# The first overflow block of a mixture of experts as a thirty-third pass of the experts' loop

## What was changed

The loop gets NX = 33 passes. Pass 32 takes overflow block 0: its tokens are found in pass 21 on VectorE (`dve_over_hot`, the same operations as in the conditional block, factored out), its indices are made with the tables of the loop, and its six loads take the expert's number from a register that SyncE reads once the list is made. The conditional blocks start at 1. Pass 32 always runs, also where no expert has overflow.

```diff
+NX = NE + 1
...
-    for e in range(NE + 1):
+    for e in range(NX + 1):
         if e < NE:
             for q in range(4):
                 rows8(("e", e, q), io["exp_w_up"][e], q)
-        if e:
+        elif e < NX:
+            items.extend((("e", e, q), None) for q in range(4))
+        if 0 < e <= NE:
             for q in range(2):
                 rows8(("e", e - 1, 4 + q), io["exp_w_down"][e - 1], q)
+        elif e:
+            items.extend((("e", e - 1, 4 + q), None) for q in range(2))
...
+    def over_rows(x, q):
+
+        w = io["exp_w_up"] if q < 4 else io["exp_w_down"]
+        w = w[bass.ds(x, 1), :, :].rearrange("a (p r) n -> p (a r n)", p=128)
+        return w[:, 4096 * (q % 4):4096 * (q % 4) + 4096]
+
+    def sp_item(e, n, who=None):
         key, parts = items[n]
         if n >= NSLOT:
             for x in spent[items[n - NSLOT][0]]:
                 e.wait_ge(*on(*x))
-        for dst, src in parts(wslot[n % NSLOT]):
+        slot = wslot[n % NSLOT]
+        for dst, src in parts(slot) if parts else [(slot[:, :], over_rows(who, key[2]))]:
             e.dma_start(dst, src).then_inc(up(*came(key), by=16), 16)
...
-    NP = 12 * NE
+    NP = 12 * NX
...
+    OVER_AT = 21
...
     def new_tables(e):
+        if e == OVER_AT:
+            return [NE]
...
-                ins = mm(e, b[:, 2 * c:2 * c + 2], hot[n % 2][:, blk_(blk)], vals[:, blk, n, :], blk == 0, blk == 3)
+                h, r = (hot[n % 2], vals[:, blk, n, :]) if n < NE else (ms[1], ms[0][:, 296 + 2 * blk:298 + 2 * blk])
+                ins = mm(e, b[:, 2 * c:2 * c + 2], h[:, blk_(blk)], r, blk == 0, blk == 3)
...
-        for n in range(NE):
+        for n in range(NX):
             pe_up(e, n)
-            if n + 1 < NE:
+            if n + 1 < NX:
                 pe_turn_x(e, n + 1)
             if n:
                 pe_down(e, n - 1)
             pe_turn_h(e, n)
-        pe_down(e, NE - 1)
+        pe_down(e, NX - 1)
         pe_overflow(e)
...
-            for ob in range(NOV):
+            for ob in range(1, NOV):
                 within.enter_context(e.If(nov > ob))
...
     def dve_hot(e, n):
+        if n == NE:
+            e.wait_ge(*on("m.tab", NE - 1))
+            ts(e, selb[:, 32:33], C("pmod")[0:96, :], ovl[0:96, 0:1], ALU.is_equal).then_inc(v.up(), 1)
+            dve_over_hot(e, 0, v).then_inc(up("m.hot", NE), 1)
+            return
...
         if stop != "mixer":
-            for n in range(n0, n1):
+            e_x = index[("e", NE, 0)]
+            for n in range(n0, e_x):
                 sp_item(e, n)
+            e.wait_ge(*on("m.ovi"))
+            who = e.value_load(ovi[0:1, 0:1], min_val=0, max_val=NE - 1)
+            for n in range(e_x, n1):
+                sp_item(e, n, who if sems.final else 0)
             sp_overflow(e)
```

More of the change, by code:

```diff
@@ L296, in came @@
         return f"w{index[key] % NSLOT}", key
-    def sp_item(e, n):
+    def over_rows(x, q):
[3 more added lines that the diff above has]
+    def sp_item(e, n, who=None):
         key, parts = items[n]
@@ L1134, in program @@
     ovi = sb("ovi", [1, 32], I32, stack=arena)
-    idx = sb("idx", [128, 64], U32, stack=arena)
+    idx = sb("idx", [128, 2 * NX], U32, stack=arena)
     idxo = sb("idxo", [128, 2], U32, stack=arena)
@@ L1176, in down_at @@
     def down_at(e):
-        return up_at(e + 1) + 8 if e + 1 < NE else NP - 4
+        return up_at(e + 1) + 8 if e + 1 < NX else NP - 4
     def piece_key(n):
@@ L1338, in pe_combine @@
         e.wait_ge(*on("m.gmT"))
-        e.wait_ge(*on("m.oA", NE - 1))
+        e.wait_ge(*on("m.oA", NX - 1))
         for f in range(8):
@@ L1461, in act_moe @@
                     up("m.hh", 2 * n + hf), 1)
-        act_down(e, NE - 1)
+        act_down(e, NX - 1)
         act_overflow(e)
-        e.wait_ge(*on("og", NE - 1))
+        e.wait_ge(*on("og", NX - 1))
         for blk in range(NB):
@@ L1469, in act_down @@
     def act_down(e, n):
-        for pc in range(1, 5 if n < NE - 1 else 1):
+        for pc in range(1, 5 if n < NX - 1 else 1):
             act_piece(e, down_at(n) + pc + 3)
@@ L1526, in dve_turn_x @@
             dve_low(e, xs[:, 1024 * hf:1024 * hf + 1024], pm.at(("x", 2 * n + hf)), "m.xh", "m.xl", 2 * n + hf)
-    def dve_hot(e, n):
+    def dve_over_hot(e, ob, w):
+        q, q2 = ms[0], ms[1]
+        sel = q[:, 0:32]
+        ts(e, sel, io32, ovl[:, ob:ob + 1], ALU.is_equal).then_inc(w.up(), 1)
+        p4 = q[:, 32:160].rearrange("p (n e) -> p n e", n=NB)
+        r4 = q[:, 160:288].rearrange("p (n e) -> p n e", n=NB)
+        pr_ = q[:, 296:304].rearrange("p (n a) -> p n a", a=2)
+        e.wait_ge(*w.last())
+        tt(e, p4, posm[:, :, :], bcm(sel, NB, 32), ALU.mult).then_inc(w.up(), 1)
+        tt(e, r4, vals[:, :, :, 1], bcm(sel, NB, 32), ALU.mult).then_inc(w.up(), 1)
+        e.wait_ge(*w.last())
+        red(e, q[:, 288:292], p4, ALU.add).then_inc(w.up(), 1)
+        e.wait_ge(*w.last())
+        ts(e, q[:, 288:292], q[:, 288:292], ovl[:, 16 + ob:17 + ob], ALU.subtract).then_inc(w.up(), 1)
+        red(e, pr_[:, :, 1], r4, ALU.add).then_inc(w.up(), 1)
+        e.tensor_copy(pr_[:, :, 0], C("tok")).then_inc(w.up(), 1)
+        e.wait_ge(*w.last())
+        for blk in range(NB):
+            ins = ts(e, q2[:, blk_(blk)], C("iota"), q[:, 288 + blk:289 + blk], ALU.is_equal)
+        return ins
+    def dve_hot(e, n):
+        if n == NE:
[3 more added lines that the diff above has]
+            return
         if n >= 2:
@@ L1700, in dve_moe @@
                 dve_overflow_list(e, LIST_AT.index(n))
-        dve_down(e, NE - 1)
+        dve_down(e, NX - 1)
         dve_overflow(e)
@@ L1716, in dve_down @@
     def dve_down(e, n):
-        for pc in range(5 if n < NE - 1 else 0):
+        for pc in range(5 if n < NX - 1 else 0):
             dve_piece(e, down_at(n) + pc + 3)
@@ L1724, in dve_overflow @@
         e.wait_ge(*on("m.pc", NP - 1))
-        e.wait_ge(*on("og", NE - 1))
+        e.wait_ge(*on("og", NX - 1))
         with ExitStack() as within:
-            for ob in range(NOV):
+            for ob in range(1, NOV):
                 within.enter_context(e.If(nov > ob))
[L1729 to L1747, removed]
+                dve_over_hot(e, ob, ov).then_inc(up("o.hot", ob), 1)
                 e.wait_ge(*on("o.tab", ob))
@@ L1772, in pool_gather @@
     def pool_gather(e, n):
-        e.wait_ge(*on("m.idx", 7 if n < 8 else n | 1))
+        e.wait_ge(*on("m.idx", 7 if n < 8 else min(n | 1, NE)))
         if n >= 2:
@@ L1806, in pool_moe @@
         pool_gather(e, 1)
-        for n in range(NE):
+        for n in range(NX):
             for pc in range(8):
                 pool_piece(e, up_at(n) + pc + 3)
-            if n + 2 < NE:
+            if n + 2 < NX:
                 pool_gather(e, n + 2)
@@ L1813, in pool_moe @@
                 pool_down(e, n - 1)
-        pool_down(e, NE - 1)
+        pool_down(e, NX - 1)
         pool_overflow(e)
-        e.wait_ge(*on("og", NE - 1))
+        e.wait_ge(*on("og", NX - 1))
         e.wait_ge(*on("m.pc", NP - 1))
@@ L1856, in sp_overflow @@
                 for q in range(6):
-                    w = io["exp_w_up"] if q < 4 else io["exp_w_down"]
-                    w = w[bass.ds(x, 1), :, :].rearrange("a (p r) n -> p (a r n)", p=128)
-                    w = w[:, 4096 * (q % 4):4096 * (q % 4) + 4096]
+                    w = over_rows(x, q)
                     if q >= NSLOT:
@@ L1862, in sp_overflow @@
                         e.wait_ge(*on(*o_lo(ob, 2 * q - 5)))
-                    elif ob == 0:
+                    elif ob == 1:
                         for y in spent[items[index[(0, "sbq")] + q - NSLOT][0]]:
```

## The computation

```python
logits = (xt @ router_w + router_b).astype(jnp.float32)
top_vals, top_idx = lax.top_k(logits, TOP_K)
...
```

## The kernel as it stood

| | before |
|---|---|
| time, median of 3 (us) | 3308.01 (3302.04 to 3313.21) |
| profiled execution: own time / span (us) | 3306.96 / 3305.1 |
| TensorE busy | 2940.3 us (89%) |
| VectorE busy | 2074.5 us (63%) |
| ScalarE busy | 1459.2 us (44%) |
| GpSimd busy | 796.6 us (24%) |
| DMA moved | 584.34 MB |
| chain that ended last | TensorE 51%, VectorE 27%, DMA 9%, waiting for issue 7%, ScalarE 5% |

### One profiled run, no edit

The page is one execution under the profiler, slowest core; times in us unless marked ns, Lnnn a source line. Parts: engine busy times, 40 slices in busy tenths (PEclk is TensorE's granted clock), DMA queues, the critical chain, the costliest instruction groups (busy, mean ns, idle before and its releaser), DMA issues.

```text
span 3305.1 us, 34598 instructions
## 1 busy us (share of the span) xinstructions
PE 2940.3 (89%) x13127; PEld 2209.2 (67%) x13127; DVE 2074.5 (63%) x2916; ACT 1459.2 (44%) x1836; POOL 796.6 (24%) x267
## 2 busy tenths in 40 slices
PE   3996888599999999999999776978899989799998
PEld 1445664578777777877777555756676767566776
DVE  4236642679999899999888654465445335644443
ACT  1134231267776766677667432343333233323331
POOL 0202500144454455445454210000000200000002
PEclk7996559599999999999999878978999999789999
DMA  6222201278988888888989644111110321210111
GB/s 234 77 90 77 77 26 71 83 297 362 366 344 347 358 339 324 354 356 349 361 354 364 253 179 154 65 52 51 52 52 26 124 83 63 77 44 34 52 51 51
DMA packets 105630, 584.34 MB, mean 177 GB/s; under 512 B 7825, under 2 KB 19089, under 8 KB 78449
## 3 DMA queue, kind: packets, MB, share of 16 engines
q1 hardware_dynamic: 91952, 531.91, 41.5%
q0 software_dynamic: 11888, 41.30, 3.4%
q10 hardware_dynamic: 1616, 8.82, 0.7%
HBM read 565.23 MB, written 25.69 MB: 179 GB/s over the span
## 4 chain that ended last, share of the span: by engine, by line
PE 51%; DVE 27%; DMA 9%; issue 7%; ACT 5%; POOL 0%; ACTq 0%; DVEq 0%; SPq 0%; POOLq 0%
PE ps L149 49%; DVE t_wl L153 12%; DMA t_w<-in_exp_w_down 7%; DVE t_ms L157 2%; ACT t_wh L169 2%; DVE t_xt L153 2%; PE ps L2074 1%; DVE t_a L161 1%; DVE t_ac L153 1%; DVE t_s L2673 1%; DMA t_yl<-yrd 1%; ACT t_s L169 1%; ACT L169 1%; DVE t_ms L161 1%; ACT t_a L169 1%
## 5 line engine op out<-in xcount | busy, mean ns | idle before, releaser
L149 PE MATMUL ps<-t_wh,t_xt 128*128 128x512 f32 x3168 | 1027.7, 401 | 30.5 <-DVE t_wl L153 21.0
L169 ACT ACTIVATE t_wh<-t_w 128x2048 fp32r<-128x2048 f32 x396 | 748.5, 1919 | 317.0 <-PE ps L149 124.8
L153 DVE TENSOR_TENSOR t_wl<-t_w,t_wh 128x2048 fp32r<-128x2048 f32 x330 | 781.8, 2420 | 123.9 <-ACT t_wh L169 123.6
L149 PEld LDWEIGHTS ps<-t_wh,t_xt 128*128 128x128 f32 x3168 | 601.3, 190 | 190.8 <-DVE t_wl L153 37.8
L149 PE MATMUL ps<-t_wl,t_xt 128*128 128x512 f32 x1584 | 628.5, 397 | 0.0
L153 POOL TENSOR_TENSOR t_wl<-t_w,t_wh 128x2048 fp32r<-128x2048 f32 x66 | 349.8, 5300 | 383.1 <-ACT t_wh L169 383.1
L149 PE MATMUL ps<-t_hh,t_ph 128*128 128x512 f32 x800 | 330.4, 413 | 28.7 <-DVE t_hl L153 22.5
L149 PEld LDWEIGHTS ps<-t_wl,t_xt 128*128 128x128 f32 x1584 | 300.7, 190 | 71.0
L153 POOL TENSOR_TENSOR t_pl<-t_w,t_ph 128x1024 fp32r<-128x1024 f32 (+1 forms) x32 | 75.9, 2373 | 1128.1 <-ACT t_ph L169 1128.1
L149 PE MATMUL ps<-t_hl,t_ph 128*128 128x512 f32 x800 | 322.1, 403 | 0.0
L149 PE MATMUL ps<-t_hh,t_pl 128*128 128x512 f32 x800 | 321.6, 402 | 0.0
(11 more groups left out here) (377 smaller groups left out, 4045.2 us busy)
## 6 DMA issues: line engine op xcount, KB each, us to landing
t_w<-in_exp_w_up SPq DMA_DIRECT2D x132, 2048.0 KB, 8.4
t_w<-in_exp_w_down SPq DMA_DIRECT2D x66, 2048.0 KB, 9.2
t_w<-in_w_in SPq DMA_DIRECT2D x27, 2048.0 KB, 7.7
t_w<-in_ada_w SPq DMA_DIRECT2D x12, 2048.0 KB, 8.0
t_w<-in_w_out SPq DMA_DIRECT2D x6, 2048.0 KB, 7.6
t_yl<-yrd POOLq DMA_DIRECT2D x8, 1024.0 KB, 16.0
t_w<-in_cmp_w SPq DMA_DIRECT2D x4, 2048.0 KB, 7.8
xd<-t_xT ACTq DMA_DIRECT2D x2, 2048.0 KB, 6.6
```

The costliest lines, as they stand in the source:

```text
L149: return e.matmul(out, lhsT, rhs, start=start, stop=stop, skip_group_check=True)
L153: return e.tensor_tensor(out, a, b, op)
L169: return e.activation(out, a, f, bias=bias, scale=scale, accum_out=acc)
```

## Forecast, written ahead of the run

The prediction took a loop pass to be near the limit of both DMA and VectorE. It summed 3308.0 - 34.2 (block becomes a pass) + 2.7 (search) - 5 (reading) to about 3271 us, 3261 to 3284 in 8 cases of 10.

## Measured

New time over old: 0.9895, so faster.

| | before | after |
|---|---|---|
| time, median (us) | 3305.03 (3301.62 to 3313.21, 4 runs) | 3271.74 (3267.21 to 3274.41, 4 runs) |
| ratio to before | | 0.9895, 95% interval 0.9878 to 0.9911 |
| profiled execution: own time / span (us) | 3306.96 / 3305.1 | 3274.01 / 3272.2 |

A forecast was written before the change was run, and what follows sets the result against it.

The forecast's parts named there:

- VectorE and DMA as what limits a pass: Experts' loop: a pass is near the limit of both, DMA busy 0.90 of the time, VectorE 32.91 of 37.80 us.
- The block's 71.5 us: Behind the loop, last expert's scatter landed to the reading's issue: the block's steps in a line, 71.5 us, go.
- A steady pass of 37.3 us: End of the experts' loop: the block as pass 33 adds about 37.3 us, so -34.2 us with the block's line gone.
- The search in the loop: Pass 21 on VectorE: finding the block's tokens there adds 2.7 us, as VectorE has little slack.
- its contention with the layer's first loads: Results' reading: three weight loads sharing its time go earlier, so it takes 23 us instead of 29.1: -5 us.
- The other side: Pass 33: register-addressed loads issue too late, it takes 71.5 us, plus search and worse collision: 3320 us; slower by over 0.3%: 0.03.

## Afterwards

### Why the prediction was right

The main cause: the block behind the loop paid for its steps one after the other, and the same work as one more pass of the loop pays little more than one period of the loop. Against a kernel without any block, whose overflow tokens are left out (3230.7 us), the block behind the loop costs 75.2 us and the thirty-third pass 41.0 us, against a period of 37.3. It is not the conditional code: with the block in its old place but always run, the time stayed at 3305.6 us, against 3305.9 beside it.

The trace shows what the line cost. In the block's 71.0 us TensorE was, by its records, busy for 46.0 and idle for 25; in a pass of 37.8 us it is busy for 36.8, with the same 144 products of weights. So of the 33 us between the two, about 24 are idle time, and about 9 are longer busy time: the search's own products (1.9 us) and the same products at a lower clock. The granted clock averaged 0.76 over the block, with stretches at both of its levels, and was 1.00, the upper one, in the pass. The prediction has the whole difference but speaks of overlap alone. It also names VectorE and DMA as what limits a pass, and TensorE is busier there than VectorE (36.8 against 32.9 us of 37.8). Which of the three sets the period was not tested; the forecast does not hang on it, as it took the period from the trace.

Point by point:

- The block's 71.5 us would go: right. Between the loop's last scatter and the issue of the reading the trace had 74.74 us and has 3.25 now.
- A steady pass of 37.3 us would come: right. The loop's last scatter moved from 21.87 us behind expert 30's to 57.61, so 35.7 us later.
- The search in the loop would cost 2.7 us, since VectorE has little slack there: about 1.6 us, of the right order, but hardly clear of the spread between executions. From the scatter of expert 19 to that of expert 23, which spans the pass with the search, four traces of kernels with it took 149.5 to 151.4 us (mean 150.6), and three without it 148.3 to 149.6 (mean 149.0). Over the whole way to expert 30's scatter the means of the same traces lie 2.7 us apart (1869.8 and 1867.1), but within each group they spread over 5 us.
- The reading would lose its contention with the layer's first loads, 5 us: right, in two parts. It shrank by 7.7 us, and 2.5 came back behind it, as the tail of additions got longer. The prediction had only the sum right: its 8.4 MB at 380 GB/s are 22 us, which would have been 7 less and not 5, and it does not name what came back. With those loads held back until the last scatter, the reading went from 21.4 to 31.6 us and the kernel from 3271.7 to 3276.7. The Trainium skill, "Trainium Kernel Development and Optimization", Key Constraints, says that DMAs issued from the queues of SyncE, ScalarE and GpSimd all run on the same 16 DMA engines and interleave; the trace agrees: the reading is issued by GpSimd and the weights by SyncE, and the reading alone moved 385 GB/s, with weights beside it 385 and 397.
- The other side, loads with a register address that come too late to run ahead: it didn't happen. In the changed kernel the six were issued from 1851.6 to 1893.6 us, beside expert 31's work, and took 7.9 to 9.8 us (up) and 9.7 and 10.5 us (down) to land, where the medians of all up and down loads are 8.4 and 9.3. The added pass took 35.7 us, not 71.5. The block of the kernel before had register addresses too, and three of its six loads were already issued ahead, at 1857.4 to 1869.7 us.

The time came to 3271.7 us where 3271 was named, with some luck. The forecast was a drop of 37 us from 3308.0; the median of before, with one more run, is 3305.0, and the drop is 33.3. The missing 4 us lie, by the traces, in the earlier passes of the loop: expert 30's scatter started 7.2 us later in after than in before, where 2.7 were forecast, and the added pass gave 1.6 us back. For the part that the search does not explain no cause was found: in the seven traces of this study that scatter started anywhere between 1864.2 and 1872.0 us, also in kernels whose loop is the old one (1864.2, 1867.8 and 1869.2), so most of it can be the spread between executions.

What the overlap is made of, by kernels that move or undo one part: moving the search, its index and the gather alone into the loop (and with them the transposes) gave 7.8 us (3298.1 against 3305.9); undoing the interleaving of the last two experts' products alone took back 11.6 us (3283.3 against 3271.7); holding the layer's loads back took 5. These are not independent of each other, and the remaining 9 us or so (loads and splits that run ahead of the up product) are argued from the order of the work, not shown by a run.

### What to carry to other kernels

Here a conditional piece of work behind a pipelined loop cost its whole chain of dependent steps (75.2 us), while as one more pass of that loop it cost little more than one period (41.0 us). What such a move is worth can be read ahead of time: the stretch from the last step of the loop to the first behind the piece, less the distance of two equal steps of the chain in neighbouring passes (71.5 less 37.3 us here, and 33.3 were measured). The price is that the pass always runs: with inputs that have no overflow, the kernel before would skip its block, and the changed one would still pay for the pass, by the kernel without a block some 41 us; such inputs were not run. Look also at what the piece held back: here the next stage's loads, which had shared the time of a transfer on the chain, went ahead of it.

### What the runs showed of the hardware

- Loads on two queues slowed each other while their sum stayed the same. With the first layer's three loads issued beside the reading, each 2 MB load took a median of 31.0 us to land in the kernel before, and 33.5 us where they were held back, against 9.2 us in the changed kernel, where they go before the reading; the rate during the reading was 385, 397 and 385 GB/s.
- Products behind waits ran slower. In the block's 71.0 us the granted clock averaged 0.76. Over the first 16.6 us it was 0.50, the lower of its two levels (1.2 GHz): TensorE was busy for 5.7 of them, and in the 28.5 us ahead of the block for 14.8. In the loop, with TensorE busy for 36.8 of 37.8 us, it was 1.00 (2.4 GHz). Both busy times hold the same 144 products of weights.
- The same 31 passes, in three kernels that don't differ in them, end up to 5 us apart (1864.2 to 1869.2 us), so a cost of 1 or 2 us inside such a loop can be read only from the mean of several traces.
